# Compression of keys and values in the two column halves of the array, with its weights and four pages loaded a stage earlier

### Which function is being tuned?

```python
def compress(kv, pe, w_cmp):
    blk = kv.reshape(B, Tp // CMP_BLOCK, CMP_BLOCK, G, d) + pe[:, None, :]
    return jnp.einsum('bnlgd,lde->bnge', blk, w_cmp)

kc = compress(k_cmp, nsa_pe[0], nsa_w_cmp[0])
vc = compress(v_cmp, nsa_pe[1], nsa_w_cmp[1])
o_cmp, p_cmp = dense_attn(q, kc, vc, q_pos, blk_end, slopes, None)
```

### What does the change do?

- The weights and the position terms are loaded in the mLSTM stage, the weights behind the load of `bqT`; the page table is loaded at the start of that stage, and the first four pages once the first state buffer has been sent out for the last time. The other twelve pages are loaded in compression. Their tiles move: the weights to where `xT_lo` lay, the pages to where the mLSTM's state lay.
- The matmuls of keys and values alternate. Keys go to partitions 0 to 63, values to partitions 64 to 127, in their own PSUM banks as before. There are now two signals (prompt, pages) where there were four.
- VectorE reads the values' sums from partitions 64 to 127.
- The two copies of `vcn` go to ScalarE, and the sixteen masked values `vbd` are made by VectorE at the start of the prompt attention.

```diff
 def stage_mlstm(nc, s, io):
+    place_compress(s)        # tiles cmp_xs, cmp_w, cmp_pe, cmp_table
...
             load_c(0)
             load_c(1)
+            sp.dma_start(s.cmp_table[:, :], io.page_table.rearrange("b n -> (b n)").unsqueeze(0)).then_inc(table_in, 16)
+            sp.dma_start(s.cmp_pe[:, :, :], io.pe_cols).then_inc(s.pe_in, 16)
+            sp.wait_ge(table_in, 16)
             for n in range(GT):
...
             sp.dma_start(s.bqT[:, :, :], io.bq_rows).then_inc(bq_in, 16)
+            for kv in range(2):
+                sp.dma_start(s.cmp_w[:, kv, :, :], io.w_cmp[kv]).then_inc(s.cw_in[kv], 16)
+            sp.wait_ge(c_sent[0], 32)
+            for i in range(4):
+                pg = sp.value_load(s.cmp_table[0:1, i:i + 1], min_val=0, max_val=io.cache_cmp_T.shape[0] - 1)
+                src = io.cache_cmp_T[bass.ds(pg, 1)].rearrange("o p kv x -> (o p) (kv x)")
+                sp.dma_start(s.cmp_xs[:, i, :, :, :].rearrange("p kv l x -> p (kv l x)"), src).then_inc(s.page_in, 16)
             sp.wait_ge(bq_in, 16)
...
 def stage_compress(nc, s, io):
...
-            sp.dma_start(table[:, :], io.page_table.rearrange("b n -> (b n)").unsqueeze(0)).then_inc(table_in, 16)
-            sp.dma_start(pes[:, :, :], io.pe_cols).then_inc(pe_in, 16)
-            for kv in range(2):
-                sp.dma_start(wc[:, kv, :, :], io.w_cmp[kv]).then_inc(w_in[kv], 16)
-            sp.wait_ge(table_in, 16)
-            for i in range(NPAGES):
+            for i in range(4, NPAGES):
...
-            def blocks(kv, prompt):
-                out = ps[0:HD, 2 * kv + prompt, 0:NB + 1] if prompt else ps[0:HD, 2 * kv, 0:P]
+            def blocks(prompt):
                 for l in range(LP):
-                    x = s.cmpX[:, kv, l, :] if prompt else xs[:, :, kv, l, :]
-                    last = pe.matmul(out, wc[:, kv, l, :], x, start=(l == 0), stop=(l == LP - 1))
+                    for kv in range(2):
+                        half, bank = slice(HD * kv, HD * kv + HD), 2 * kv + prompt
+                        out = ps[half, bank, 0:NB + 1] if prompt else ps[half, bank, 0:P]
+                        x = s.cmpX[:, kv, l, :] if prompt else xs[:, :, kv, l, :]
+                        last = pe.matmul(out, wc[:, kv, l, :], x, start=(l == 0), stop=(l == LP - 1))
                 last.then_inc(sums, 1)
-            pe.wait_ge(pos_done, 1)
             for kv in range(2):
                 pe.wait_ge(w_in[kv], 16)
-                blocks(kv, 1)
+            pe.wait_ge(pos_done, 1)
+            blocks(1)
             pe.wait_ge(page_in, 16 * NPAGES)
-            for kv in range(2):
-                blocks(kv, 0)
+            blocks(0)
...
             dve.wait_ge(v_psum, 1)
-            link(dve.tensor_copy(s.vbd[:, 0, :], ps[:, 7, 0:HD]))
-            for h in range(BH - 1, -1, -1):
-                dve.tensor_scalar(s.vbd[:, h, :], s.vbd[:, 0, :], s.hm[:, h:h + 1], None, ALU.mult)
-            last = None
+            dve.tensor_copy(s.vbd[:, 0, :], ps[:, 7, 0:HD]).then_inc(v_read, 1)
+
+        @block.scalar
+        def _(act):
+            act.wait_ge(v_psum, 1)
             for q in range(2):
-                last = dve.tensor_copy(s.vcn[:, 2 * q:2 * q + 2, :, :].rearrange("k j g e -> k (j g e)"), ps[0:8, 4 + q, :])
-            last.then_inc(v_read, 1)
+                act.copy(s.vcn[:, 2 * q:2 * q + 2, :, :].rearrange("k j g e -> k (j g e)"), ps[0:8, 4 + q, :]).then_inc(v_read, 1)
...
 def stage_attend_prompt(nc, s, io):
...
+            for h in range(BH - 1, -1, -1):
+                dve.tensor_scalar(s.vbd[:, h, :], s.vbd[:, 0, :], s.hm[:, h:h + 1], None, ALU.mult)
             dve.wait_ge(gate_exp, 1)
```

More of the change, by code:

```diff
@@ L485, in stage_project, with place_compress @@
     sem.clear()
+def place_compress(s):
+    at = s.at
+    s.cmp_xs = at("xs", 42968, [P, DB * NPG, 2, CB // 2, 8])
+    s.cmp_w = at("wc", 9984, [P, 2, CB // 2, HD])
+    s.cmp_pe = at("pes", 42208, [P, 2, CB // 2])
+    s.cmp_table = at("table_c", 42272, [1, DB * NPG], I32)
 def stage_mlstm(nc, s, io):
+    place_compress(s)
     at, r4 = s.at, s.free
@@ L564, in stage_mlstm @@
         n_turned, n_copied, y_psum, y_done = sem("n_turned"), sem("n_copied"), sem("y_psum"), sem("y_done")
+        table_in = sem("cmp_table_in")
         m0_in, n0_in, small_out, c_out = sem("m0_in"), sem("n0_in"), sem("small_out"), sem("c_out")
@@ L1021, in stage_compress @@
     LP = CB // 2
[L1022 to L1028, removed]
+    xs, wc, pes, table = s.cmp_xs, s.cmp_w, s.cmp_pe, s.cmp_table
+    vcT = at("vcT", a0 + 64, [HD, KV, REP, 8])
+    vsT = at("vsT", a0 + 192, [HD, KV, DB, 4])
+    pcol = at("pcol", a0 + 320, [P, 2])
     slope_row = s.slope_row = at("slope_row", 936, [P, BH])
     sbias, newd, cbias, qs, qd = s.smp_bias, s.smp_newd, s.smp_cbias, s.smp_q, s.smp_qd
[L1031 to L1035, removed]
+    cols = at("cols_s", a0 + 352, [P, 16])
+    icol = at("icol", a0 + 368, [P, 8], I32)
+    tmp = at("stmp", a0 + 376, [P, BH])
+    v1 = at("nv1", a0 + 392, [P, 4, TS])
+    v2 = at("nv2", a0 + 520, [P, 4, TS])
     slope, t4, b2, nb2, t8 = (cols[:, i:i + 1] for i in range(5))
@@ L1038, in stage_compress @@
     with ExitStack() as ctx:
-        page_in, table_in, w_in, pe_in = sem("page_in"), sem("table_in"), [sem("cmp_w0"), sem("cmp_w1")], sem("pos_in")
+        page_in, w_in, pe_in = s.page_in, s.cw_in, s.pe_in
         pos_done, sums, v_psum, v_read, chain, masks = (sem("pos_done"), sem("cmp_sums"), sem("vc_psum"), sem("vc_read"),
@@ L1150, in _ @@
             link(dve.tensor_scalar(newd[:, :, :], newd[:, :, :], slope, None, ALU.mult))
-            dve.wait_ge(sums, 2)
[L1152 to L1160, removed]
+            dve.wait_ge(sums, 1)
+            dve.tensor_copy(pcol[0:HD, 0:1], ps[0:HD, 1, NB:NB + 1])
+            link(dve.tensor_copy(pcol[HD:P, 1:2], ps[HD:P, 3, NB:NB + 1]))
+            src = ps[0:HD, 1, 0:NB].rearrange("e (g n) -> e g n", g=KV)
+            link(dve.tensor_scalar(s.kcP[0:HD, :, :], src, pcol[0:HD, 0:1], None, ALU.add))
+            dve.tensor_copy(s.kcP[HD:P, :, :], s.kcP[0:HD, :, :])
+            src = ps[HD:P, 3, 0:NB].rearrange("e (g n) -> e g n", g=KV)
+            for r in range(REP):
+                dve.tensor_scalar(vcT[:, :, r, :], src, pcol[HD:P, 1:2], None, ALU.add)
+            dve.wait_ge(sums, 2)
             for kv in range(2):
-                src = ps[0:HD, 2 * kv, 0:P].rearrange("e (b h g n) -> e h b g n", b=DB, h=NPG, g=KV)
+                half = slice(HD * kv, HD * kv + HD)
+                src = ps[half, 2 * kv, 0:P].rearrange("e (b h g n) -> e h b g n", b=DB, h=NPG, g=KV)
                 for h in range(NPG):
@@ L1165, in _ @@
                         vsT[:, :, :, 2 * h:2 * h + 2].rearrange("e g b n -> e b g n")
-                    last = dve.tensor_scalar(dst, src[:, h], pcol[:, kv:kv + 1], None, ALU.add)
+                    last = dve.tensor_scalar(dst, src[:, h], pcol[half, kv:kv + 1], None, ALU.add)
             last.then_inc(vrep_ready, 1)
             dve.wait_ge(v_psum, 1)
-            link(dve.tensor_copy(s.vbd[:, 0, :], ps[:, 7, 0:HD]))
-            for h in range(BH - 1, -1, -1):
-                dve.tensor_scalar(s.vbd[:, h, :], s.vbd[:, 0, :], s.hm[:, h:h + 1], None, ALU.mult)
-            last = None
+            dve.tensor_copy(s.vbd[:, 0, :], ps[:, 7, 0:HD]).then_inc(v_read, 1)
+        @block.scalar
+        def _(act):
+            act.wait_ge(v_psum, 1)
             for q in range(2):
-                last = dve.tensor_copy(s.vcn[:, 2 * q:2 * q + 2, :, :].rearrange("k j g e -> k (j g e)"), ps[0:8, 4 + q, :])
-            last.then_inc(v_read, 1)
+                act.copy(s.vcn[:, 2 * q:2 * q + 2, :, :].rearrange("k j g e -> k (j g e)"), ps[0:8, 4 + q, :]).then_inc(v_read, 1)
     sem.clear()
@@ L2835, in program @@
         s.smp_in = [ctx.enter_context(nc.semaphore(f"smp_in{j}")) for j in range(4)]
+        s.cw_in = [ctx.enter_context(nc.semaphore(f"cw_in{kv}")) for kv in range(2)]
+        s.page_in = ctx.enter_context(nc.semaphore("page_in"))
+        s.pe_in = ctx.enter_context(nc.semaphore("pe_in"))
         s.smp_wk = ctx.enter_context(nc.semaphore("smp_wk"))
```

### What does the profiler show before the change?

The page is one execution under the profiler, slowest core; times in us unless marked ns, Lnnn a source line. Parts: engine busy times, 40 slices in busy tenths (PEclk is TensorE's granted clock), DMA queues, the critical chain, the costliest instruction groups (busy, mean ns, idle before and its releaser), DMA issues.

```text
span 2389.2 us, 33699 instructions
## 1 busy us (share of the span) xinstructions
PE 2226.0 (93%) x13094; PEld 1923.6 (81%) x13094; DVE 1500.6 (63%) x3076; ACT 964.2 (40%) x1699; POOL 887.3 (37%) x589
## 2 busy tenths in 40 slices
PE   5999979977998898999998998999999999999997
PEld 5798978767555796378998998999998787888886
DVE  3334232332775332537898997967636788988886
ACT  2122322220775320111334665666645454545452
POOL 1000223211110000001487674867757555655530
PEclk8999999986998598999999999999999999999999
DMA  5233323345100133333587897889998999999992
GB/s 183 79 135 109 108 92 119 110 145 127 63 1 2 55 136 133 125 94 112 174 294 267 282 318 245 298 320 355 341 332 327 392 392 380 387 396 385 385 363 114
DMA packets 190198, 518.01 MB, mean 217 GB/s; under 512 B 15652, under 2 KB 85400, under 8 KB 185304
## 3 DMA queue, kind: packets, MB, share of 16 engines
q1 hardware_dynamic: 139192, 331.33, 39.3%
q0 software_dynamic: 50848, 184.53, 21.0%
HBM read 446.18 MB, written 73.75 MB: 218 GB/s over the span
## 4 chain that ended last, share of the span: by engine, by line
PE 44%; DVE 7%; DMA 3%; issue 1%; ACT 1%; SPq 0%; POOL 0%; DVEq 0%; POOLq 0%
PE ps_e L2277 21%; PE ps_e L2299 5%; PE ps_e L2252 5%; PE ps_e L2248 5%; PE ps_e L2249 5%; PE ps_e L2269 3%; DMA u_raw<-in_peer_uT 2%; DVE row L2573 2%; PE ps_e L2237 1%; DMA e_gate<-gate_tables 1%; DVE oh L2514 1%; ACT one_b L2350 0%; DVE y_pack L2581 0%; DVE one_a L2558 0%; DVE oh L2509 0%
## 5 line engine op out<-in xcount | busy, mean ns | idle before, releaser
L2248 PE MATMUL ps_e<-hTh,u_hi 128*128 128x384 f32 x1024 | 357.2, 349 | 0.3 <-ACT gelu_out L2343 0.3
L2202 POOL DMA_INDIRECT row<-in_peer_v,sparse_idx x160 | 277.0, 1732 | 212.1 <-DVE y L2581 162.0
L2209 POOL TENSOR_TENSOR u_lo<-u_raw,u_hi 128x1024 fp32r<-128x1024 f32 x128 | 317.0, 2477 | 99.7 <-ACT u_hi L2337 97.2
L2249 PE MATMUL ps_e<-hTl,u_hi 128*128 128x384 f32 x1024 | 349.2, 341 | 0.0
L2277 PE MATMUL ps_e<-v_hi,w_hi 128*128 128x512 f32 x768 | 242.7, 397 | 4.8 <-DVE v_lo L2601 3.4
L2277 PE MATMUL ps_e<-v_lo,w_hi 128*128 128x512 f32 x768 | 240.6, 394 | 0.0
L2277 PE MATMUL ps_e<-v_hi,w_lo 128*128 128x512 f32 x768 | 240.6, 394 | 0.0
L2601 DVE TENSOR_TENSOR v_lo<-v_raw,v_hi 128x1024 fp32r<-128x1024 f32 x128 | 161.3, 1262 | 92.5 <-ACT v_hi L2376 92.5
L2202 POOL DMA_INDIRECT row<-in_peer_u,sparse_idx x150 | 157.8, 1052 | 120.4 <-DVE sparse_hid L2573 70.4
L2252 PE MATMUL ps_e<-hTh,u_lo 128*128 128x384 f32 x1024 | 201.1, 338 | 0.3 <-POOL u_lo L2209 0.3
L2248 PEld LDWEIGHTS ps_e<-hTh,u_hi 128*128 128x128 f32 x1024 | 196.0, 191 | 0.6 <-ACT u_hi L2337 0.6
(11 more groups left out here) (494 smaller groups left out, 4640.0 us busy)
## 6 DMA issues: line engine op xcount, KB each, us to landing
u_raw<-in_peer_uT SPq DMA_DIRECT2D x128, 512.0 KB
v_raw<-in_peer_v SPq DMA_DIRECT2D x32, 2048.0 KB
hidden_gelu<-gelu_out SPq DMA_DIRECT2D x64, 384.0 KB
gate_tables<-g_buf SPq DMA_DIRECT2D x48, 512.0 KB
e_gate<-gate_tables SPq DMA_DIRECT2D x32, 768.0 KB, 12.7
gelu_in<-hidden_gelu SPq DMA_DIRECT2D x32, 768.0 KB
w_raw<-in_w_tiles SPq DMA_DIRECT2D x45, 512.0 KB, 3.5
gw_raw<-in_merge_tiles SPq DMA_DIRECT2D x16, 512.0 KB, 3.7
```

The lines of the kernel that those rows point to most:

```text
L2202: pool.indirect_dma_start(out=row[:, :], out_offset=None, in_=io.peer_u if i < U_END else io.peer_v, in_offset=bass.IndirectOffsetOnAxis(a ...
L2209: pool.tensor_tensor(u_lo[:, n % UB, :, :], u_raw[:, n % UB, :, :], u_hi[:, n % UB, :, :].bitcast(F32), ALU.subtract).then_inc(ul_done, 1)
L2248: pe.matmul(ps[:, n % 2, 0:TD], u_hi[:, n % UB, dc, :], hTh[:, dc, :], start=(dc == 0), stop=False)
L2249: pe.matmul(ps[:, n % 2, 0:TD], u_hi[:, n % UB, dc, :], hTl[:, dc, :], start=False, stop=False)
```

### How long did it take before?

| what | us |
|---|---|
| time, median of 3 runs (lowest, highest) | 2388.49 (2386.81, 2393.23) |
| the profiled execution: its own time | 2390.85 |
| the profiled execution: its span | 2389.2 |
| TensorE busy in the span (93%) | 2226.0 |
| last gate store of the mLSTM issued | 513.04 |
| load of `bqT` (2,176 KB) issued | 513.41 |
| page table asked for, in compression | 526.38 |
| `cmpX` copy of the position term starts | 528.47 |
| first matmul of the prompt attention starts | 573.11 |

### What happened to the run time?

The kernel now needs 0.58% less time.

The changed kernel took 2376.00 us (median of 7 runs, 2373.70 to 2382.56); the kernel before, beside it, took 2390.33 us (7 runs, 2386.81 to 2393.23). The ratio is 0.9942 with a 95% interval of 0.9923 to 0.9962, so the medians lie 14.3 us apart. The profiled execution of the changed kernel took 2380.93 us (span 2379.2 us), one of the longer of the seven, so times late in its trace flatter the change less than the median does.

A forecast was written before the change was run, and what follows sets the result against it. The prediction took compression, a serial stretch between two barriers, to lose time for the whole kernel. Savings of 13.5 + 2.7 us, less 2 us for the mLSTM, made about 14 us: forecast 2374 us, range 2366 to 2383.

The forecast's parts named there:

- The main cause: Compression is a serial stretch between two barriers, so what it loses the whole kernel loses; about 14 us to save.
- Prompt matmuls are bound by weight loads, which alternating does not shorten, and end at 542.3 us: Compression: 128 records at 108 ns, 13.83 us at half clock, only start earlier, at an estimated 528.5 us.
- The wait for the pages nearly goes: Compression, TensorE's second wait, until 548.93 us before: pages there by about 537 to 542 us.
- Twelve pages take 9.8 us at 322 GB/s: Page loads left in compression: 3.1 MB, paced by transfer rate, there by about 537 to 542 us.
- Page matmuls take 10 us, beginning at half clock, at the rate of alternating halves seen in prompt attention: Compression: 7 us at full clock, 14 at half; 10 us taken, ending near 552.5 instead of 566.0, 13.5 us saved.
- The end of the stage saves about 2.7 us: Compression's tail: copies on ScalarE and masked values moved to VectorE's wait save about 2.7 of 3.96 us.
- The megabytes pulled into the mLSTM cost about 2 us at its end: End of the mLSTM: 3 MB share it with bqT and output stores; 2 us allowed.
- The sum of about 14 us: Whole kernel: 13.5 us up to the page matmuls' end plus 2.7 for the tail minus 2 for the mLSTM.
- the worst case: mLSTM's closing transfers wait behind 3 MB (10 us), page matmuls stay at half clock: about 2396 us; slower had chance 0.04.

### Why was the prediction right, and which steps were not?

It forecast 2374 us, range 2366 to 2383, and the kernel took 2376.00 us, 14.3 us less than before. The main cause stands: three separate losses of one serial stage were removed, and each was shown by itself. Put into the kernel before alone, the alternating column halves brought prompt attention's first matmul 6.56 us nearer to the last load of the mLSTM (`bqT`), the earlier loads 6.82 us, and the shortened end of the stage 3.23 us. Their sum is 16.61 us; all three together brought 16.20 us. (The medians of these three kernels fell by 4.9, 6.4 and 2.3 us, 13.5 us together, each uncertain by some 5 us either way.)

- *Prompt matmuls are bound by weight loads, which alternating does not shorten, and end at 542.3 us.* This step failed. The prompt's matmuls took 6.60 us instead of 13.83 us and ended at 534.5 us, most of that at half clock (53 ns a record instead of 108 ns; a matmul leaves two records). In different column halves the weight loads overlap too (128 of them in 6.52 us instead of 13.72 us), so a serial sum of loads was the wrong model. With keys and values still in turn, but both written to the same column half, the prompt's matmuls took 13.83 us again. TensorE: Matmul & The Clock Gate in the Trainium skill, Part 3, says that weight loads overlap with matmuls in flight only when the row group differs. Here both use all 128 rows and only the columns differ, and two records passed in the time of one; the measurement decides.
- *The wait for the pages nearly goes.* This failed as well, as a result of the first: it grew from 2.94 to 7.54 us. The forecast had the page matmuls start at 542.3 us, when the prompt's matmuls end; they started at 542.01 us, when the last page landed (forecast for 537 to 542 us). So a prompt too long and a wait too short added up to the right start, by luck.
- *Twelve pages take 9.8 us at 322 GB/s.* This term was too small: from the first issue in compression (526.11 us) to the first page matmul passed 15.9 us, so the last page came at the late end of the forecast. By the traces the limit was SyncE, which issued a page in about 1.1 us (13.33 us for twelve, 17.30 us for sixteen before), and not the transfer rate, which was down at 203 GB/s from 537 to 542 us; no run changed this pace. Counted from the load of `bqT`, the page matmuls start 6.0 us earlier than before: SyncE issues the first page of compression 2.0 us earlier, and four pages fewer take 4.0 us less.
- *Page matmuls take 10 us, beginning at half clock, at the rate of alternating halves seen in prompt attention.* Right: 9.85 us instead of 17.07 us, at 54 ns a record when the clock was full.
- *The end of the stage saves about 2.7 us.* Right in kind, a little small: from the first read of the page sums to prompt attention's first matmul it took 4.06 us instead of 7.07 us, and alone it saved 3.23 us.
- *The megabytes pulled into the mLSTM cost about 2 us at its end.* They cost nothing that shows: from the `bqT` load to GpSimd's first instruction in compression passed 12.99 us before and 12.92 us after. In the kernel before, the DMA engines had stood idle from 523.8 to 526.4 us (busy share 0.00); in the changed one their share was 1.01 from 523 to 525 us.
- *The sum of about 14 us.* Its closeness to the 14.3 us of the medians is in part luck. Without the 2 us set aside for the mLSTM the forecast was 13.5 + 2.7 = 16.2 us, and 16.20 us were gained up to prompt attention; what was lost again was lost elsewhere. The 2396 us that were named for the worst case do not follow from its terms: 10 us from a late end of the mLSTM and 4 us from page matmuls at half clock, taken from 16.2 us, leave a kernel 2 us faster, at about 2386 us. Neither loss occurred.
- *Not in the sum:* prompt attention's first matmuls took 12.29 us instead of 13.82 us. The clock was full until they began (1.00 from 552 to 555.9 us), where before it had fallen already (0.50 from 570 to 573 us). The shorter end of the stage does not bring this by itself: with it alone the same matmuls took 13.83 us. Against that, sample attention became longer by 2.3 us: from the last copy of prompt attention's output to the first cast of the merge passed 72.0 us before (752.5 to 824.5) and 74.3 us after (734.3 to 808.6). The windows of that stage show where, before and then after (a row has the stretch in us, then the busy time and records of PE, PEld, DVE, ACT and POOL, then the granted clock, the DMA share and GB/s):

```profile
770.00:780.00 10.00, 10.00 (x94) 8.06 (x93) 2.21 (x11) 0.58 (x1) 0.00 (x0) 0.50 0.01 2
780.00:784.00 4.00, 4.00 (x51) 3.68 (x50) 1.08 (x7) 1.43 (x6) 0.00 (x0) 0.93 0.01 2
784.00:824.00 40.00, 31.46 (x229) 28.03 (x228) 8.69 (x24) 6.99 (x12) 0.00 (x0) 0.50 0.12 41
```

```profile
752.00:762.00 10.00, 10.00 (x96) 8.03 (x95) 2.37 (x13) 0.59 (x1) 0.00 (x0) 0.51 0.01 2
762.00:766.00 4.00, 4.00 (x32) 3.74 (x32) 0.93 (x5) 1.43 (x6) 0.00 (x0) 0.50 0.00 0
766.00:808.00 42.00, 33.57 (x246) 29.99 (x244) 8.59 (x23) 6.89 (x12) 0.00 (x0) 0.50 0.11 38
```

In the second of the three stretches TensorE had a granted clock of 0.93 before and 0.50 after, and got through 51 against 32 records in 4 us. These instructions are not touched by the change; they only come at another time.

With these two, the first cast of the merge stands 15.0 us nearer to the `bqT` load than before (808.6 - 512.47 against 824.5 - 513.41), beside the 14.3 us between the medians. What comes behind is not settled to the microsecond. From prompt attention's first matmul to the end of the span the six profiled executions took from 1810.8 to 1823.2 us: 1816.1 us before and 1823.2 us after, but 1811.4 us with only the end of the stage changed, which does not touch what follows prompt attention. So the span of the one profiled execution after, 10 us shorter than before, may understate a change whose medians differ by 14.3 us. Whether the change costs or gives anything behind the merge cannot be told from this scatter, and was not measured.

### What carries over to other kernels?

Find which event the next piece of work waits for before adding up savings: halving the prompt's matmuls was worth nothing, because the last page's arrival set the start of what follows, while moving loads ahead of a barrier, to where the DMA engines stood idle, moved that arrival by 6.65 us. Ask also what paces such loads: here it was their issue, at about 1.1 us each, so what counted was the number of loads still to be issued, by the traces. What a faster issue would bring was not tried. Two independent products with 64 columns of weights each are worth placing in different column halves, taken in turn (54 ns a record here); alternating accumulators in one half brought nothing (109 ns). In stages of a few tens of microseconds, measure between two events in the trace: here 31 runs of one kernel went from 2384.94 to 2403.72 us, and a saving of 3.23 us could not be seen in ten runs of the kernel that had it.

### What was not expected of the hardware?

Matmuls with only 33 moving columns gained from the column halves as much as those with 128: 13.83 to 6.60 us against 17.07 to 9.85 us, the former nearly all at half clock (0.50 from 527.8 to 532 us). Whether their 108 ns a record in one half is the weight load itself or the sequence of load and matmul was not separated.

The sixteen masked values took 3.72 us on VectorE at the start of prompt attention and 2.69 us at the end of compression, with the same instructions. What they ran beside was different, and the cause was not tried.
